# Prompt tiles ranked ahead of the last tile, and the first expert's rows gathered early

## Chip, core and metric

The kernel runs on one core of one Trainium2 chip. The number that counts is the device time of one launch in microseconds (us). Engines are named as the profile names them: PE is the matrix engine, PEld its weight loads, DVE the vector engine, ACT the scalar engine with its function tables, POOL the engine that issues the software DMAs (indirect gathers and scatters among them), SP the engine that only issues DMAs. Each engine runs its own list of instructions strictly in the order in which they are written; between engines there are only semaphores.

## What is computed

One layer of a streaming encoder over 512 prompt tokens and 64 sample tokens, 1024 features each. A mixer (projection, pooling, attention, output projection) gives `x`; then comes a mixture of 16 experts in 4 groups, of which each token uses two. The reference for this part, cut to what matters:

```python
h2 = rmsnorm(x, g_ffn)
g_logits = h2 @ w_group + b_group            # 4 groups
g_idx = argmax(g_logits); g_gate = softmax(g_logits)[g_idx]
e_sel = (h2 @ w_erouter + b_erouter).reshape(B, T, 4, 4)[g_idx]
top_v, top_i = top_k(e_sel, 2)
top_w = softmax(top_v) * g_gate
for e in range(16):                          # dense in the reference
    he = silu(h2 @ w_gate[e]) * (h2 @ w_up[e])
    moe += combine[:, e] * (he @ w_down[e])
y = rmsnorm(x + moe, g_final)
```

## The kernel before

Tokens lie in five tiles: t = 0 to 3 are the prompt (128 rows each), t = 4 is the last tile, the sample (64 rows). The mixer is worked off tile by tile. In its last stage PE projects tile t (`project_out`), DVE adds the residual (`residual`, L1744), PE transposes the result (`transpose_h2`) and computes 20 router logits (`router_logits`, L1041), while DVE and ACT normalise the rows; POOL stores the normalised rows `h2n` to DRAM (`h2_rows`, L646 to L648), from where the experts' rows are gathered later.

Between the mixer and the experts stands the routing, done once for all five tiles:

- DVE compares the logits pairwise and marks each token's two experts (L1805 to L1819, `mask_ready`).
- PE runs filler matmuls, `keep_running(9, 4)` (L1067), then the rank product with a triangular matrix and with ones (L1069 to L1073, `rank_full`), which numbers the tokens of each expert, then `keep_running(5, 4)`.
- DVE makes a one-hot matrix for an expert (`expert_onehot`, L1835); PE multiplies it with token numbers (`slot_tokens`, L1079); DVE turns that into an index column (`to_index`, L1838, `idx_ready`); POOL gathers the rows with it (`gather_h2`, L654). This is done for the first three experts in turn, with fillers between (L1112 to L1117).
- PE transposes the gathered rows of expert 0 (`transpose_rows`, L1092). DVE brings feature chunks 0 to 3 into `xT` (`rows_out`, L1842) and ACT chunks 4 to 7 (L1429). Then the gate and up products start (`gate_up`, L1099).
- Meanwhile DVE computes the token weights and a table (L1858 to L1899, `tab_ready`). In it L1865 signals `gate_in` for the second time. ACT has waited for that since L1422; it then takes an exponential (L1423), loads the table of Silu and runs a one-element Silu (L1424), and only behind these stand L1431 to L1435, its part of expert 0's `xT`.

The expert loop then handles one expert after the other in a ring of four weight buffers: `gate_up`, transposes of the next expert's rows, `down` (L1107), and the list products of a later expert (`slot_lists`, L1086). The order on each engine is written by hand; nothing is scheduled by a planner. After the first expert's list work DVE also runs `count_overflow` (L1903 to L1929). SP loads weights: `load_down(0)`, `load_up(2)` once the mixer's last product is done (L521), `load_down(2)` after the first gather has landed (L526), expert 3 after the second (L528).

## Time and profile before

| | us |
|---|---|
| median of 3 runs (lowest, highest) | 470.04 (469.01, 470.77) |
| the profiled execution's own time | 473.08 |
| its span, first to last instruction | 471.2 |
| mixer and routing, until the first gate product of expert 0 | 268.1 |
| experts, until the last instruction | 203.1 |
| PE busy, DVE busy, ACT busy, POOL busy | 438.6, 230.6, 150.4, 108.9 |
| mean granted PE clock, as a share of full speed | 0.963 |

The profile is one execution. A timeline row gives start, duration, engine, line, the operation with the number of instructions merged into it, and in brackets how long the engine had been idle and who ended that. A window row gives an engine's busy time in a stretch and the granted PE clock, 1.00 being 2.4 GHz and 0.50 being 1.2 GHz.

### The profile page before, as it was taken

Reading aid. Unit: us, or ns where it says so; the run is one execution under the profiler, and the core shown is the slowest. Engines: PE = TensorE matmul, PEld = TensorE weight load, DVE = VectorE, ACT = ScalarE, POOL = GpSimd, SP = SyncE. Lnnn points to the kernel's source line nnn. Section 1 sums busy time; section 2 is a strip of 40 time slices with the busy share of each in tenths; the row PEclk is TensorE's granted clock in tenths of the full one; section 3 lists DMA queues with packets and bytes.
Section 4 is the critical chain, followed back from the end, with each engine's and each line's share of the span. In section 5 each row is a group of like instructions: output and inputs, shape, how many; then the busy total and the mean of one; then the engine's idle time right before and its main releaser. Section 6 shows DMA issues by size and latency. Waiting matters only on the chain. (4 is left out here: it accounts for less than half of the span.)

```text
span 471.2 us, 7533 instructions
## 1 busy us (share of the span) xinstructions
PE 438.6 (93%) x2858; PEld 355.5 (75%) x2858; DVE 230.6 (49%) x595; ACT 150.4 (32%) x397; POOL 108.9 (23%) x200
## 2 busy tenths in 40 slices
PE   6899999999999969999998799999999999999960
PEld 3686999988867746888875487888888888888840
DVE  2655233526688976253224836222455555554450
ACT  5465322425567745221113211111222222222240
POOL 2010001100442352200000402222244444444211
PEclk9899999999999958999997999999999999999995
DMA  7851606224000299041116499999999999952110
GB/s 258 277 160 46 213 1 200 79 54 135 1 3 0 106 427 380 7 171 54 71 64 224 157 413 370 346 345 346 354 343 365 312 368 344 363 215 71 62 34 19
DMA packets 32073, 91.39 MB, mean 194 GB/s; under 512 B 11193, under 2 KB 11705, under 8 KB 27942
## 3 DMA queue, kind: packets, MB, share of 16 engines
q1 hardware_dynamic: 20790, 71.97, 41.6%
q0 software_dynamic: 11248, 18.96, 11.3%
q8 instruction: 21, 0.34, 0.3%
q14 instruction: 14, 0.11, 0.1%
HBM read 86.38 MB, written 26.01 MB: 239 GB/s over the span
## 5 line engine op out<-in xcount | busy, mean ns | idle before, releaser
L1099 PE MATMUL ps<-region_p,region_a 128*128 128x128 f32 x512 | 59.0, 276 | 0.0
L1099 PEld LDWEIGHTS ps<-region_p,region_a 128*128 128x128 f32 x512 | 57.9, 192 | 0.5 <-issue 0.5
L772 PE MATMUL ps<-region_a_r,region_w_r 128*128 128x288 f32 x192 | 56.5, 294 | 0.0
L1945 DVE TENSOR_TENSOR region_t<-region_t,ps 128x256 f32<-128x256 f32 x16 | 6.7, 421 | 75.0 <-PE ps L1099 75.0
L770 PE MATMUL ps<-region_a_r,ring_r 128*128 128x288 f32 x128 | 40.6, 317 | 0.0
L771 PE MATMUL ps<-region_a_r,ring_r 128*128 128x288 f32 x128 | 37.7, 295 | 0.0
L1439 ACT ACTIVATE region_t<-ps 128x256 f32<-128x256 f32 x16 | 6.1, 383 | 95.6 <-PE ps L1099 95.6
L772 PEld LDWEIGHTS ps<-region_a_r,region_w_r 128*128 128x128 f32 x192 | 36.1, 188 | 0.0
L1429 ACT ACTIVATE region_p<-ps,gffn_sb 128x128 f32<-128x128 f32 x64 | 18.2, 368 | 51.5 <-PE ps L1092 51.5
L771 PE MATMUL ps<-region_w_r,mix_r 128*128 128x512 f32 (+1 forms) x80 | 31.3, 391 | 0.0
L1099 PE MATMUL ps<-region_p,ring 128*128 128x128 f32 x256 | 29.6, 277 | 1.3 <-DVE region_p L1842 1.3
L1099 PEld LDWEIGHTS ps<-region_p,ring 128*128 128x128 f32 x256 | 28.9, 192 | 1.5 <-DVE region_p L1842 1.5
L1099 PE MATMUL ps<-region_p,region_w 128*128 128x128 f32 x256 | 29.5, 276 | 0.0
L1107 PE MATMUL ps<-region_a,region_t 128*128 128x512 f32 x64 | 28.9, 594 | 0.5 <-DVE region_t L1945 0.5
L1099 PEld LDWEIGHTS ps<-region_p,region_w 128*128 128x128 f32 x256 | 29.0, 192 | 0.5 <-issue 0.5
L770 PEld LDWEIGHTS ps<-region_a_r,ring_r 128*128 128x128 f32 x128 | 24.1, 188 | 6.9 <-issue 3.3
L659 POOL DMA_INDIRECT out_y_prompt<-region_x,lists x12 | 11.9, 991 | 70.3 <-DVE region_x L1968 66.8
L654 POOL DMA_INDIRECT region_x<-h_rows,lists x13 | 13.2, 1018 | 48.0 <-DVE slot_w L1940 45.5
L771 PEld LDWEIGHTS ps<-region_a_r,ring_r 128*128 128x128 f32 x128 | 24.1, 188 | 0.0
L1305 ACT ACTIVATE region_p<-ps,negm 128x128 f32<-128x128 f32 (+4 forms) x40 | 20.7, 527 | 7.5 <-DVE negm L1633 7.4
L1601 DVE TENSOR_SCALAR region_q<-ps 128x288 f32<-128x288 f32 x8 | 3.7, 458 | 39.7 <-PE ps L772 39.7
L1744 DVE TENSOR_TENSOR region_q<-ps,region_q 128x512 f32<-128x512 f32 (+1 forms) x10 | 6.9, 689 | 29.2 <-PE ps L772 27.5
(310 smaller groups left out, 923.3 us busy)
## 6 DMA issues: line engine op xcount, KB each, us to landing
region_a<-in_w_gate SPq DMA_DIRECT2D x8, 1024.0 KB, 7.5
region_a<-in_w_up SPq DMA_DIRECT2D x8, 1024.0 KB, 10.6
region_a<-in_w_down SPq DMA_DIRECT2D x8, 1024.0 KB, 12.4
region_w<-in_w_in SPq DMA_DIRECT2D x2, 2048.0 KB, 10.3
region_w<-in_w_out SPq DMA_DIRECT2D x2, 2048.0 KB, 8.1
ring<-in_w_gate SPq DMA_DIRECT2D x4, 1024.0 KB, 8.7
ring<-in_w_up SPq DMA_DIRECT2D x4, 1024.0 KB, 11.0
ring<-in_w_down SPq DMA_DIRECT2D x4, 1024.0 KB, 12.6
```

The source lines that it names most:

```text
L654: pool.indirect_dma_start(out=dst, out_offset=None, in_=src, in_offset=bass.IndirectOffsetOnAxis(ap=at, axis=0), bounds_check=T - 1, oob_i ...
L659: pool.indirect_dma_start(out=dst, out_offset=bass.IndirectOffsetOnAxis(ap=at, axis=0), in_=src, in_offset=None, bounds_check=n - 1, oob_i ...
L770: pe.matmul(out, lhs_hi, rhs_hi, start=first, stop=False)
L771: pe.matmul(out, lhs_hi, rhs_lo, start=False, stop=False)
L772: return pe.matmul(out, lhs_lo, rhs_hi, start=False, stop=last)
L1099: ins = pe.matmul(ps[:, bank, c * P:(c + 1) * P], w[:, k, c * P:(c + 1) * P], xT[:, b, k, :], start=(k == 0), stop=(k == KC - 1))
L1107: ins = pe.matmul(ps[:, 4 + half, :], heT[:, b, c, :], wd_sb[slot][:, c, half * 512:(half + 1) * 512], start=(c == 0), stop=(c == FC - 1))
L1305: ins = act.activation(prob[0:m, n % 2, c, 0:w], ps[0:m, 2 * (n % 2) + c, 0:w], ACT.Exp, bias=negm[0:m, n % 2, c:c + 1], scale=-1.0, accum ...
L1429: return act.activation(xT[:, b, k, :], ps[:, 1, (k - 4) * P:(k - 3) * P], ACT.Copy, scale=gffn_sb[:, k:k + 1])
L1439: act.activation(gact[:, i % 2], ps[:, 2, 0:FE].rearrange("p (c s) -> p c s", c=FC), ACT.Silu).then_inc(gact_ready, 1)
L1744: dve.tensor_tensor(x2[0:n, t, c], ps[0:n, 2 * (t % 2) + half, :], x2[0:n, t, c], ALU.add).then_inc(x2_ready, 1)
L1945: dve.tensor_tensor(heT[:, i % 2], gact[:, i % 2], ps[:, 3, 0:FE].rearrange("p (c s) -> p c s", c=FC), ALU.mult).then_inc(he_ready, 1)
```

## The change

The prompt's part of the routing is done as soon as the prompt's logits exist, before the last tile's are. The marking becomes a function `choose(lo, hi)`, called for tiles 0 to 3 before the last residual and for tile 4 where the whole was. A short rank product for the prompt tiles, a one-hot of expert 0 over them and its token product stand around the last tile's transposes; an extra index column leads to `gather_first`, which gathers expert 0's prompt rows into a buffer that was set to zero (`xg_first`, half of `yf`). POOL does this ahead of the store of the last tile's rows.

The last tile's rows of expert 0 are not gathered: `first_rows` on PE, in place of the transposes, multiplies the gathered rows with the identity and adds the product of the last tile's rows (still on chip in `h2n`) with a one-hot of 64 rows (`oh_last`). These are 16 plain float32 products in place of 8 transposes. The fillers between the token products are gone. The token products of experts 0 and 1 come behind `first_rows`, that of expert 2 behind the first `gate_up`, where the transposes of the next rows now stand ahead of the lists. ACT now takes chunks 0 to 3 of expert 0 (after the first half of `first_rows`) and DVE chunks 4 to 7 (after the second). On DVE the part from L1858 on comes behind that evacuation, two `to_index` and the one-hot of expert 3. ACT's instructions at L1420 to L1424 stay where they were.

```diff
@@ gpsimd
+            pool.memset(xg_first, 0.0)
...
-            pool.wait_ge(op_full, 2 * NT)
-            pool.wait_ge(h2_stored[0], 48)
-            pool.wait_ge(h2_stored[1], 32)
+            for t in range(PT):
+                store_h2(t)
...
-                pool.wait_ge(idx_ready, i + 1 if i < EARLY else i + EARLY + 1)
+                pool.wait_ge(idx_ready, i + 2 if i < EARLY else i + EARLY + 2)
...
+            def gather_first():
+                pool.wait_ge(tab_made, 1)
+                pool.wait_ge(h2_stored[0], 32)
+                pool.wait_ge(h2_stored[1], 32)
+                pool.wait_ge(idx_ready, 1)
+                rows_in(xg_first, h2_dram[0:N_PROMPT, :], idx[:, EARLY:EARLY + 1], xg_loaded[0], N_PROMPT)
...
+            gather_first()
+            store_h2(PT)
+            pool.wait_ge(op_full, 2 * NT)
+            pool.wait_ge(h2_stored[0], 48)
+            gather_h2(1)
+            gather_acc(0)
+            gather_acc(1)
+            gather_h2(2)
@@ tensor
             project_out(NT - 1, 1, pools)
+            pe.wait_ge(mask_ready, 1)
+            pe.wait_ge(h2T_act, PT)
+            pe.matmul(ps[:, 5, 0:PT * E], tri[:, :], msum_b[:, 0:PT, :].rearrange("p t e -> p (t e)"), start=True, stop=False)
+            for t in range(PT - 1):
+                ins = pe.matmul(...)
+            ins.then_inc(rank_full, 1)
             transpose_h2(NT - 1)
+            pe.wait_ge(early_onehot, 1)
+            for t in range(PT):
+                ins = pe.matmul(ps[:, 6, 0:2], onehot_all[:, 0, t, :], tokv[:, t, :], start=(t == 0), stop=(t == PT - 1))
+            ins.then_inc(idx_full, 1)
             router_logits(NT - 1)
             keep_running(9, 4)
-            pe.wait_ge(mask_ready, 1)
+            pe.wait_ge(mask_ready, 2)
...
-            for i in range(EARLY):
+            def first_rows():
+                src = xg_first.rearrange("p (q k) -> p k q", k=KC)
+                last = h2n[0:N_SAMPLE, PT % 2, :].rearrange("p (q k) -> p k q", k=KC)
+                pe.wait_ge(x2_ready, NT)
+                pe.wait_ge(xg_loaded[0], 16)
+                for half in range(2):
+                    for k in range(4 * half, 4 * half + 4):
+                        pe.matmul(ps[:, half, (k % 4) * P:(k % 4 + 1) * P], src[:, k, :], ident[:, :], start=True, stop=False)
+                        if k == 0:
+                            pe.wait_ge(oh_last_ready, 1)
+                            pe.wait_ge(h2n_ready, NT)
+                        ins = pe.matmul(ps[:, half, (k % 4) * P:(k % 4 + 1) * P], last[:, k, :], oh_last[0:N_SAMPLE, :],
+                                        start=False, stop=True)
+                    ins.then_inc(first_half if half == 0 else xg_transposed, 1)
+            first_rows()
+            for i in range(2):
                 pe.wait_ge(onehot_ready, i + 1)
-                if i >= 2:
-                    pe.wait_ge(idx_ready, i - 1)
+                pe.wait_ge(idx_ready, 1)
                 slot_tokens(i)
-                keep_running((3, 3, 12)[i], 4)
-            pe.wait_ge(x2_ready, NT)
-            pe.wait_ge(xg_loaded[0], 16)
-            transpose_rows(0, xg_transposed)
...
                 gate_up(u, b, gate_full, up_full)
                 if first:
+                    pe.wait_ge(onehot_ready, EARLY)
+                    pe.wait_ge(idx_ready, 2)
+                    slot_tokens(EARLY - 1)
+                if left is None or left >= 1:
+                    pe.wait_ge(xg_loaded[1 - b], it * (8 * RING) + 16 * ((u + 1) // 2 + 1))
+                    transpose_rows(1 - b, xg_transposed)
+                if first:
                     pe.wait_ge(tab_ready, 1)
                     for n in range(2):
                         lists_of(n)
@@ scalar (behind the unchanged L1420 to L1424)
             act.wait_ge(h2T_dve, NT)
-            act.wait_ge(xg_transposed, 1)
-            for k in range(4, KC):
-                ins = rows_out(0, k)
+            act.wait_ge(first_half, 1)
+            for k in range(4):
+                ins = act.activation(xT[:, 0, k, :], ps[:, 0, k * P:(k + 1) * P], ACT.Copy, scale=gffn_sb[:, k:k + 1])
             ins.then_inc(xT_act, 1)
@@ vector
+            choose(0, PT).then_inc(mask_ready, 1)
             residual(NT - 1, 1)
+            dve.wait_ge(rank_full, 1)
+            e0 = expert_at(0)
+            step(dve.scalar_tensor_tensor(rm[:, 0:PT, e0:e0 + 1], ..., ALU.add, ALU.mult))
+            dve.wait_ge(h2_stored[1], 32)
+            dve.tensor_tensor(onehot_all[:, 0, 0:PT], iota_1[:, 0:PT], ..., ALU.is_equal).then_inc(early_onehot, 1)
             h2T_evac(NT - 1)
+            dve.wait_ge(idx_full, 1)
+            dve.tensor_scalar(idx[:, EARLY:EARLY + 1], ps[:, 6, 0:1], ps[:, 6, 1:2], float(NOWHERE), ALU.add, ALU.add).then_inc(idx_ready, 1)
             h2_factor(NT - 1)
...
+            step(choose(PT, NT))
             dve.memset(msum_b[N_SAMPLE:P, NT - 1, :], 0.0).then_inc(mask_ready, 1)
...
-            for i in range(2):
-                expert_onehot(i)
-                dve.wait_ge(idx_full, i + 1)
-                to_index(i).then_inc(idx_ready, 1)
+            dve.tensor_scalar(oh_last[0:N_SAMPLE, :], iota_one[0:N_SAMPLE, :], rm[0:N_SAMPLE, PT, e0:e0 + 1], None,
+                              ALU.is_equal).then_inc(oh_last_ready, 1)
+            dve.tensor_tensor(onehot_all[:, 0, PT:NT], iota_1[:, PT:NT], ..., ALU.is_equal).then_inc(onehot_ready, 1)
+            expert_onehot(1)
             expert_onehot(2)
-            expert_onehot(3)
-            dve.wait_ge(idx_full, EARLY)
-            to_index(EARLY - 1).then_inc(idx_ready, 1)
             step(dve.tensor_copy(rank_sb, ps[:, 5, 0:(NT + 1) * E]))
...
+            dve.wait_ge(xg_transposed, 1)
+            dve.tensor_tensor(xT[:, 0, 4:8, :], ps[:, 1, :].rearrange("p (k s) -> p k s", k=4),
+                              wide(gffn_sb[:, 4:8], [P, 4, P]), ALU.mult).then_inc(xT_dve, 1)
+            for i in range(2):
+                dve.wait_ge(idx_full, i + 2)
+                to_index(i).then_inc(idx_ready, 1)
+            expert_onehot(3)
             for c in range(2):
                 ins = dve.scalar_tensor_tensor(m12[:, c]...)
...
-            dve.wait_ge(h2T_act, NT)
-            dve.wait_ge(xg_transposed, 1)
-            rows_out(0).then_inc(xT_dve, 1)
...
             for i in range(E - 1):
                 he_out(i)
                 if i == 0:
+                    dve.wait_ge(idx_full, EARLY + 1)
+                    to_index(EARLY - 1).then_inc(idx_ready, 1)
+                dve.wait_ge(xg_transposed, i + 2)
+                rows_out((i + 1) % 2).then_inc(xT_dve, 1)
+                if i == 0:
                     lists_out(0)
                     lists_out(1)
-                dve.wait_ge(xg_transposed, i + 2)
-                rows_out((i + 1) % 2).then_inc(xT_dve, 1)
```

## Rows read from the trace of the kernel before

**Rows 1.** The page's first part: busy us, share of the span, instructions.
```profile
PE 438.6 (93%) x2858; PEld 355.5 (75%) x2858; DVE 230.6 (49%) x595; ACT 150.4 (32%) x397; POOL 108.9 (23%) x200
```

**Rows 2.** Timeline of PE, late experts: start, us, engine, line, operation, count.
```profile
351.01 7.39 PE L1099 MATMUL ps<-region_p,region_w 128*128 128x128 f32 x64
362.68 7.39 PE L1099 MATMUL ps<-region_p,ring 128*128 128x128 f32 x64
```

**Rows 3.** Timeline, all engines, from the prompt's last logits to the first gather.
```profile
245.80 1.05 PE L1041 MATMUL ps<-wr,region_v 128*128 128x20 f32 x8
...
249.69 0.68 DVE L1744 TENSOR_TENSOR region_q<-ps,region_q 64x512 f32<-64x512 f32 x1 [2.29 <-PE ps L772]
...
253.78 4.02 PE L828 MATMUL ps<-ones 128*128 128x512 bf16 x9
...
254.21 0.29 DVE L1808 TENSOR_TENSOR region_k<-region_k 128x75 f32<-128x75 f32 x1
...
255.91 0.24 DVE L1817 SCALAR_TENSOR_TENSOR region_k<-region_k 128x80 bf16<-128x80 f32 x1
...
257.59 0.29 PE L1069 MATMUL ps<-region_k,tri 128*128 128x96 bf16 x1
...
257.93 1.76 PE L828 MATMUL ps<-ones 128*128 128x512 bf16 x5
...
258.39 0.83 DVE L1835 TENSOR_TENSOR region_v<-iota_one,rm 128x640 bf16<-128x640 f32 x1
...
259.83 0.22 DVE L1838 TENSOR_SCALAR idx<-ps 128x1 int32<-128x1 f32 x1 [0.61 <-PE ps L1079]
...
261.02 1.14 POOL L654 DMA_INDIRECT region_x<-h_rows,idx  x1 [5.93 <-DVE idx L1838]
```

**Rows 4.** Timeline, all engines, from the token weights to expert 0's first product.
```profile
263.18 0.39 DVE L1859 SCALAR_TENSOR_TENSOR region_k<-region_k 128x80 f32<-128x80 f32 x2
...
264.61 0.21 ACT L1423 ACTIVATE region_k<-region_k 128x5 f32<-128x5 f32 x1 [7.66 <-DVE region_k L1865]
264.83 1.28 ACT L1424 ACT_TABLE_LOAD   x1
...
265.64 1.13 PE L1092 MATMUL ps<-ident,region_x 128*128 128x128 f32 x8 [0.58 <-DMA region_x<-h_rows,idx]
...
266.13 0.20 ACT L1424 ACTIVATE warm<-gmix_sb 128x1 f32<-128x1 f32 x1
...
266.87 1.14 ACT L1429 ACTIVATE region_p<-ps,gffn_sb 128x128 f32<-128x128 f32 x4 [0.54 <-PE ps L1092]
266.98 0.81 DVE L1842 TENSOR_TENSOR region_p<-ps,gffn_sb 128x512 f32<-128x512 f32 x1
...
268.11 7.38 PE L1099 MATMUL ps<-region_p,ring 128*128 128x128 f32 x64 [1.34 <-DVE region_p L1842]
...
270.40 0.35 DVE L1899 CAST region_q<-region_k 128x80 bf16<-128x80 f32 x1
```

**Rows 5.** Timeline, the down product of expert 0.
```profile
276.55 3.60 PE L1107 MATMUL ps<-ring,region_t 128*128 128x512 f32 x8
```

**Rows 6.** Windows: length, busy us of PE, PEld, DVE, ACT, POOL, then granted clock.
```profile
13.00:14.00 1.00, 0.86 (x3) 0.54 (x3) 1.00 (x4) 0.25 (x1) 0.00 (x0) 0.62 0.99 324
...
16.00:17.00 1.00, 1.00 (x9) 1.00 (x7) 0.00 (x0) 0.00 (x0) 0.00 (x0) 0.67 0.93 289
...
252.00:253.00 1.00, 0.93 (x10) 0.96 (x11) 0.79 (x6) 0.29 (x1) 0.00 (x0) 0.59 1.01 418
...
259.00:260.00 1.00, 1.00 (x10) 0.52 (x9) 0.39 (x3) 0.00 (x0) 0.00 (x0) 1.00 0.00 0
```

**Rows 7.** DMA issues, 253 to 255 us: tensor, queue, KB, us to landing.
```profile
h_rows<-region_v POOLq DMA_DIRECT2D x1, 256.0 KB, 4.3
```

**Rows 8.** DMA issues, 267 to 274 us, the third gather of rows.
```profile
region_x<-h_rows,idx POOLq DMA_INDIRECT x1, 9.8
```

**Rows 9.** Timeline of POOL, its first store of normalised rows.
```profile
204.41 0.60 POOL L648 DMA_DIRECT2D h_rows<-region_v  x1 [11.24 <-DVE region_v L1758]
```

More of the change, by code:

```diff
@@ L1128, in lists_of @@
                     pe.wait_ge(onehot_ready, i + n + 1)
-                    pe.wait_ge(idx_ready, i + n + (2 if first else EARLY - 1))
+                    pe.wait_ge(idx_ready, i + n + EARLY + (1 if first and n == 0 else 0))
                     slot_lists((u + n) % RING * EPG + it + (u + n) // RING, (u + n) % RING)
@@ L1139, in expert @@
                         lists_of(n)
-                if left is None or left >= 1:
-                    pe.wait_ge(xg_loaded[1 - b], it * (8 * RING) + 16 * ((u + 1) // 2 + 1))
-                    transpose_rows(1 - b, xg_transposed)
                 pe.wait_ge(he_ready, i + 1)
@@ L1790, in _ @@
                                    wide(rs[:, 0, 0:PT], [P, PT, NL]), ALU.mult))
-            dve.tensor_tensor(prompt_lg, prompt_lg, bias[:, :].unsqueeze(1).to_broadcast([P, PT, NL]), ALU.add)
-            residual(NT - 1, 1)
+            step(dve.tensor_tensor(prompt_lg, prompt_lg, bias[:, :].unsqueeze(1).to_broadcast([P, PT, NL]), ALU.add))
+            quads = lg.rearrange("p t (q j) -> p (t q) j", j=EPG)
+            place_e = place[:, :, 1:G + 1, :]
+            of_group = wide(g1h, T44)
@@ new lines, in _, with choose @@
+            iota_t = iota_row[:, :].unsqueeze(1).to_broadcast([P, NT, P])
+            iota_1 = iota_one[:, :].unsqueeze(1).to_broadcast([P, NT, P])
+            def choose(lo, hi):
+                r = slice(lo * (G + 1), hi * (G + 1))
+                for s in range(1, EPG):
+                    n = EPG - s
+                    dve.tensor_tensor(beats[:, r, EPG * s:EPG * s + (EPG + 1) * (n - 1) + 1:EPG + 1],
+                                      quads[:, r, 0:n], quads[:, r, s:EPG], ALU.is_ge)
+                    ins = dve.tensor_tensor(beats[:, r, s:s + (EPG + 1) * (n - 1) + 1:EPG + 1],
+                                            quads[:, r, s:EPG], quads[:, r, 0:n], ALU.is_gt)
+                step(ins)
+                step(dve.tensor_reduce(place[:, lo:hi].rearrange("p t q j -> p (t q j)"),
+                                       beats[:, r, :].rearrange("p q (j i) -> p (q j) i", i=EPG), X, ALU.add))
+                step(dve.tensor_scalar(g1h[:, lo:hi, :], place[:, lo:hi, 0, :], 1.0, None, ALU.is_lt))
+                return dve.scalar_tensor_tensor(msum_b[:, lo:hi, :].rearrange("p t (g j) -> p t g j", g=G), place_e[:, lo:hi], 2.0,
+                                                of_group[:, lo:hi], ALU.is_lt, ALU.mult)
```

54 lines of the change are left out of this document (23 added, 31 removed).

## The prediction

> **What bounds the kernel now.** I read the page first: PE is busy 438.6 us, 93% of the span [rows 1], so either PE's work shrinks or one of its few idle spans does. In the expert loop one gate-up product follows the other at a distance of 11.67 us [rows 2], with no idle time in its rows: the loop is PE's own work, and a change ahead of it shifts it as a whole. So what counts is when expert 0's first product starts, 268.11, and what its neighbourhood costs after that. The timeline between the mixer and that product [rows 3, 4] shows a chain that hops between engines. The last residual ends at 250.37. The last tile is transposed, routed and marked, and the marks are ready at about 256.2. PE however stands in nine fillers until 257.59 and only then does the rank product. DVE's one-hot starts at 258.39, the index is ready at 260.05, POOL starts the gather at 261.02, and the rows are there at 265.64. Transposes take 1.13, the two evacuations are done by 268.01, and the product starts at 268.11. The gather, from the index to the landed rows, is 5.6 us of this and is what the change wants to hide.
>
> **Ahead of the gather.** The prompt's logits are complete at 246.85 [rows 3]. Scaling and bias are two DVE instructions, some 0.5 us. The marking took from 254.21 to 256.15, 1.94 us for five tiles; for four I take the same. It ends at 249.4, before the residual that started at 249.69, so it costs nothing; if it were 1 us longer, it would delay that residual by 0.7. PE's short rank product (four small products, about 0.4 by the whole one, 257.59 to 258.1) falls into the idle span from 249.65 to 250.4 that the residual leaves. The one-hot over four tiles is at most the 0.83 of five and lies beside the last tile's transposes. Its token product comes while DVE evacuates those. The index column needs one 0.22 instruction on DVE and is ready at about 252.2. POOL took 0.97 from index to issue: the gather is issued at 253.2. POOL's store of the last tile (L648) is queued behind it by about 1 us, and only a later gather waits for that store. The memset of the empty rows stands ahead of POOL's first store, where POOL was idle for 11.24 us [rows 9]; anything up to that is free. The extra DVE instruction pushes the last tile's factor by 0.2 to 0.3, hidden under router products that PE ends at 253.8.
>
> **When the rows land.** Without other traffic the trace has 4.62 us from issue to use, which gives 257.8. But SP has just issued three transfers, and the last tile's store, issued at 254.5, took 4.3 us to land [rows 7]. The same for the gather gives 257.5 from its issue; a gather issued amid weight loads took 9.8 [rows 8] and would land at 263.0. I take 259.5: that is where the store landed (258.8) plus as much again as a second small transfer behind it. PE can't use them sooner anyway, since nine fillers still hold the whole rank product to 257.59 and five more end near 259.6 [rows 3]. The shorter marking of the last tile (0.6 saved) ends under the nine fillers too: worth nothing. So `first_rows` starts at 259.6, bounds 257.6 and 263.0.
>
> **The new product.** 16 plain float32 products: the 32 products of a gate-up appear as 64 instructions in 7.38 us [rows 4], so 16 are 32 instructions of 0.115, 3.7 us, in place of 1.13 for the transposes. The small one-hots it needs from DVE start at 258.4 and are done before. `first_rows` ends at 263.3. Had nothing else stood in the way, DVE's 0.81 would let the first gate product start at 264.2, 3.9 us earlier than now.
>
> **What stands in the way.** ACT has to bring four of the eight chunks, and its four copies are queued behind L1422 to L1424: wait for the second `gate_in`, exponential, table load, one Silu. That signal comes from DVE's L1865, and L1865 now comes behind DVE's wait for the end of `first_rows`. Before, this part ran while the gather was under way and was over at 266.33, before the transposes ended. Now it is a chain of its own, step by step from 263.3: wake 0.1; evacuation 0.75 (0.81 in its row, 0.7 in later ones); two `to_index` 0.45; the one-hot of expert 3, 0.83; from L1859 to the signal 1.43 (263.18 to the exponential at 264.61); exponential 0.22; table load 1.30 to the next start; one-element Silu 0.22; four copies 1.14; wake 0.1 [rows 4]. That is 6.5 us, so the first gate product starts at 269.8, 1.7 later than now. PE has two token products in that time and then waits for about 6 us. DVE itself is done with its other work at about 260.8 (four one-hots and a copy behind the rank product at 258.1) and only waits until 263.3, some 2.5 us in which that chain could have run.
>
> The row of the load shows it at 264.83 and the next activation at 266.13, 0.02 behind its 1.28 [rows 4]. The Trainium skill (ScalarE: Activation LUTs, What ACT_TABLE_LOAD costs) adds a drain of about 1.38 us to each switch, 2.66 in all; on this chain that would make the sum 1.4 us longer, and the trace shows no such drain around this load.
>
> **PE's clock after the wait.** The clock fell to 0.50 twice in places like this: between 13 and 14 us, after PE had idled through most of the three us before, and between 252 and 253, after the gaps that start at 249.65 [rows 6]. A wait of 6 us, from 263.8 to 269.8, is longer than either gap, so I expect the first gate-up to start at half clock. It came back between 16 and 17 after dense work from 12.8, 3.9 us, and at 259.0 after fillers from 253.78, 5.2 us [rows 3, 6]. At half clock a gate-up advances half as fast, so the loss is half of that: 2.0 to 2.6. I take 2.0, from the first, because there too dense products follow the idle time at once. The lower bound is 0, if the clock doesn't fall.
>
> **Inside expert 0.** Before, 1.06 us lay between the end of gate-up (275.49) and the first down product (276.55) [rows 4, 5]. Now a token product (0.2 to 0.3) comes ahead of the transposes, and the lists come last and wait for DVE's third `to_index`, which stands behind its product with the gate; that wait ends before the transposes do. I take 0.3. DVE's table chain ended at 270.75; moved behind ACT's exponential by 2.1 us (266.9 against 264.8) it ends at about 272.5, under a gate-up that lasts beyond 277. Expert 1's rows are gathered from about 265.4 and land near 270, also under it. Expert 2's gather now waits for the third index, in DVE's list after the gate-up, so about 11 us are left until its transposes; 9.8 was the longest landing here, so it fits, with 1 us to spare. SP's load of expert 3 starts with the second gather's landing, some 3 us later than before; it isn't needed for 30 us.
>
> **Sum.** 1.7 (start) + 0.3 + 2.0 (clock) = 4.0. The profiled execution, 473.08, would become 477.1. It was 3.0 above the median of the runs; against the median, 470.04, the sum gives 474.0, 0.9% slower.
>
> **Rivals.** (a) The clock stays up or is back within an instant: 1.7 + 0.3, 472.0. For it: PE idled for 0.58 and 1.34 us just before expert 0, and yet its gate-up took 7.38, as later ones do [rows 2, 4]. Against: the wait is four times the longer of these. (b) The early rows pay: ACT's exponential is served early enough that only `first_rows` counts. The gate product starts at 264.2, so -3.9 + 0.3, 466.4. It decides on whether L1865 runs before 263.3 - 1.9 = 261.4; against it speaks the order written on DVE, where the wait for `first_rows` comes first. (c) The gather is late. It shares its time with two 1 MB loads and a 256 KB store, and everything behind shifts with it: landing at 263.0 [rows 8] adds 3.4, half of that 1.7; a late gather for expert 2 adds up to 1 more. With 2.6 for the clock this gives 476.3 to 478. (d) ACT drains around its load. By the nearest row, a time as long again as the load, 1.28: 475.3. The page named above has 1.38 for it.
>
> **How the numbers follow.** Forecast 0.57 (474.0, by itself 472.6 to 475.5), (a) 0.20, (b) 0.06, (c) 0.13, (d) 0.04. The range leaves out (b) and the far half of (c), which is about 0.12, and the low edge of (a): 471.3 to 477.2. Half a per cent, 2.35 us, is about what a measurement can tell from no change. (a) lies within it mostly, and a small part of the forecast does; (b) is the faster side. Faster 0.07, same 0.22, slower 0.71.
>
> **What would show it.** Right: `first_rows` at about 259.6 with 32 instructions in 3.7 us; on ACT the second exponential near 266.7, released by DVE L1865, and its first copies after 268.4 with their input ready since 261.5; PE idle for some 6 us and then the first gate product, released by ACT and not by DVE; windows at 0.50 behind that; later experts again 11.67 apart. Wrong: a first gate product released by DVE near 264 (rival b); a wait of PE for the gather (c); a clock of 1.00 through 270 (a). The largest risk is the size of the clock's term, since it depends on when the clock falls and returns.

## The result and the profile after

| | before | after |
|---|---|---|
| median (lowest, highest), 10 runs of each | 470.37 (468.15, 472.30) | 483.47 (481.23, 486.22) |
| the profiled execution's own time, its span | 473.08, 471.2 | 484.53, 482.7 |
| PE busy | 438.6 | 446.7 |
| mean granted PE clock | 0.963 | 0.944 |

The ratio is 1.0287 with a 95% interval of 1.0257 to 1.0318: the changed kernel is 13.1 us slower by the medians, 12.1 to 15.0 by the interval. Ratios here and below leave out a run that is over 1.5% above the fastest of its kernel, and they are not exactly the quotients of the medians. The prediction had 474.0, 4 us slower, and a range up to 477.2. The sign was right and the size was not.

The page of the kernel after, first its busy line, then from its costliest groups the four gate-ups from the buffer `ring`, of which expert 0's has an idle span ahead of it:

```profile
PE 446.7 (93%) x2872; PEld 363.7 (75%) x2872; DVE 232.0 (48%) x608; ACT 150.5 (31%) x397; POOL 109.6 (23%) x201
...
L1129 PE MATMUL ps<-region_p,ring 128*128 128x128 f32 x256 | 32.1, 290 | 5.6 <-issue 5.6
```

PE is busy for 8 us more than in [rows 1], at the same share: most of the loss counts as work of PE, not as idle time. The 5.6 us are the wait for ACT. The timeline of the kernel after shows both (PE's steps from the fillers to the first gate-up, and what DVE, ACT and POOL do around them; L1129 is the gate-up product, L1150 and L1154 are the two products of `first_rows`):

```profile
248.00 0.68 DVE L1790 TENSOR_TENSOR region_q<-ps,region_q 64x512 f32<-64x512 f32 x1 [0.48 <-PE ps L790]
...
251.40 1.13 POOL L659 DMA_INDIRECT region_x<-h_rows,idx  x1 [15.40 <-DVE idx L1871]
...
256.14 1.87 PE L846 MATMUL ps<-ones 128*128 128x512 bf16 x5
...
258.10 0.71 PE L1150 MATMUL ps<-ident,region_x 128*128 128x128 f32 x2
258.74 0.74 PE L1154 MATMUL ps<-region_q,region_v 64*128 64x128 f32 x2
...
269.26 0.84 PE L1154 MATMUL ps<-region_q,region_v 64*128 64x128 f32 x2
270.04 0.42 PE L1109 MATMUL ps<-tokv,region_v 128*128 128x2 bf16 x10
270.21 0.69 DVE L1915 TENSOR_TENSOR region_p<-ps,gffn_sb 128x512 f32<-128x512 f32 x1 [11.49 <-PE ps L1154]
...
273.21 0.21 ACT L1469 ACTIVATE region_k<-region_k 128x5 f32<-128x5 f32 x1 [18.66 <-DVE region_k L1929]
...
273.44 1.28 ACT L1470 ACT_TABLE_LOAD   x1
...
274.73 0.20 ACT L1470 ACTIVATE warm<-gmix_sb 128x1 f32<-128x1 f32 x1
...
274.84 1.12 ACT L1480 ACTIVATE region_p<-ps,gffn_sb 128x128 f32<-128x128 f32 x4
...
276.06 9.90 PE L1129 MATMUL ps<-region_p,ring 128*128 128x128 f32 x64 [5.60 <-issue]
```

`first_rows` runs without a gap from 258.10 to 270.1, 12.0 us where the prediction had 3.7. Behind it stands the chain that the prediction described, and the gate product follows ACT's fourth copy.

Executions differ early in the mixer, far ahead of the part that was changed (the last section says how), so I measure from the start of the last tile's residual, R: 249.69 before [rows 3], 248.00 after. From R to the first gate product it was 18.42 us and is 28.06, 9.64 more. From there to expert 1's gate product it was 12.13 [rows 2, 4] and is 14.87 (it starts at 290.93), 2.74 more; 2.52 of that is the gate-up, 9.90 against 7.38. The experts after that are 11.67 apart as before, but for one late wait for gathered rows:

```profile
408.36 7.39 PE L1129 MATMUL ps<-region_p,region_w 128*128 128x128 f32 x64
416.20 1.16 PE L1122 MATMUL ps<-ident,region_x 128*128 128x128 f32 x8 [0.45 <-DMA region_x<-h_rows,lists]
420.76 7.39 PE L1129 MATMUL ps<-region_p,ring 128*128 128x128 f32 x64
```

This distance is 12.40, 0.73 more. The sum, 9.64 + 2.74 + 0.73 = 13.11, is what the last gate-up is later relative to R (194.32 before, 207.42 after), and it is close to the 13.1 us of the medians; that both agree to a tenth is chance, since the interval is 3 us wide.

The windows of the kernel after (for each stretch the busy time and number of instructions of PE, PEld, DVE, ACT and POOL, then PE's granted clock, the DMA share and GB/s) hold something that the prediction did not have:

```profile
260.00:261.00 1.00, 1.00 (x4) 0.80 (x4) 0.00 (x0) 0.00 (x0) 0.00 (x0) 0.94 0.99 410
261.00:262.00 1.00, 1.00 (x4) 0.78 (x4) 0.00 (x0) 0.00 (x0) 0.00 (x0) 0.50 1.06 434
...
280.00:281.00 1.00, 1.00 (x7) 1.00 (x6) 0.00 (x0) 0.00 (x0) 0.00 (x0) 0.50 0.93 352
281.00:282.00 1.00, 1.00 (x9) 1.00 (x9) 0.00 (x0) 0.00 (x0) 0.00 (x0) 0.82 1.03 410
282.00:283.00 1.00, 1.00 (x11) 1.00 (x10) 0.00 (x0) 0.38 (x1) 0.00 (x0) 1.00 1.02 426
```

The clock falls at 261, in the midst of `first_rows` and not in the wait behind it, while PE is recorded as busy throughout. It is back 5.3 us into the gate-up. How much of the time the weight loads take doesn't tell the two stretches apart: PEld is busy for 0.80 where the clock falls and for 1.00 in the gate-up, where it rises and stays.

### The profile page after: what moved, and what is told of

Read it like the earlier page. It is cut to its first block and busy times, and to the rows that moved or that the text cites. A ratio compares the mean times of both kernels' runs of the same rounds, so it can differ in the third digit from the quotient of the medians.

```text
span 482.7 us, 7583 instructions
## 1 busy us (share of the span) xinstructions
PE 446.7 (93%) x2872; PEld 363.7 (75%) x2872; DVE 232.0 (48%) x608; ACT 150.5 (31%) x397; POOL 109.6 (23%) x201
## 5 line engine op out<-in xcount | busy, mean ns | idle before, releaser
L1129 PE MATMUL ps<-region_p,region_a 128*128 128x128 f32 x512 | 59.0, 276 | 0.0
L1129 PEld LDWEIGHTS ps<-region_p,region_a 128*128 128x128 f32 x512 | 57.9, 192 | 0.5 <-issue 0.5
L1129 PE MATMUL ps<-region_p,ring 128*128 128x128 f32 x256 | 32.1, 290 | 5.6 <-issue 5.6
L1129 PEld LDWEIGHTS ps<-region_p,ring 128*128 128x128 f32 x256 | 31.4, 206 | 5.7 <-issue 5.7
L1475 ACT ACTIVATE region_p<-ps,gffn_sb 128x128 f32<-128x128 f32 x60 | 17.1, 368 | 51.4 <-PE ps L1122 51.4
L1129 PE MATMUL ps<-region_p,region_w 128*128 128x128 f32 x256 | 29.5, 276 | 0.0
L1129 PEld LDWEIGHTS ps<-region_p,region_w 128*128 128x128 f32 x256 | 29.0, 192 | 0.5 <-issue 0.5
L1137 PEld LDWEIGHTS ps<-region_a,region_t 128*128 128x128 f32 x64 | 11.5, 190 | 11.9 <-issue 11.5
```

The source lines that it names most:

```text
L1129: ins = pe.matmul(ps[:, bank, c * P:(c + 1) * P], w[:, k, c * P:(c + 1) * P], xT[:, b, k, :], start=(k == 0), stop=(k == KC - 1))
L1137: ins = pe.matmul(ps[:, 4 + half, :], heT[:, b, c, :], wd_sb[slot][:, c, half * 512:(half + 1) * 512], start=(c == 0), stop=(c == FC - 1))
L1475: return act.activation(xT[:, b, k, :], ps[:, 1, (k - 4) * P:(k - 3) * P], ACT.Copy, scale=gffn_sb[:, k:k + 1])
```

## The experiments

Theory: the 8.3 us lie in how the products of `first_rows` are written, and two things in them are unlike the gate-up from which they were priced. The stationary operand is read at every eighth element (32 bytes apart), and operands of 128 and of 64 rows alternate. Rivals: only one of the two counts; or neither does, and the products are slow because the clock falls or because the early gather and its traffic disturb them. The second question was whether the wait for ACT and the clock cost what the prediction said. All comparisons are with the kernel before, run on the same chip.

**Neighbouring features, order kept.** Both products read 128 neighbouring features in place of every eighth.

```diff
-                src = xg_first.rearrange("p (q k) -> p k q", k=KC)
-                last = h2n[0:N_SAMPLE, PT % 2, :].rearrange("p (q k) -> p k q", k=KC)
+                src = xg_first.rearrange("p (k q) -> p k q", k=KC)
+                last = h2n[0:N_SAMPLE, PT % 2, :].rearrange("p (k q) -> p k q", k=KC)
```

> The changed kernel, but first_rows takes 128 neighbouring features of a row as its stationary operand instead of every eighth one, in both of its products; expert 0 then gets its features in the wrong order, so this part of the computation is altered. Everything else is as in the changed kernel. Theory S (the weight load of a plain float32 product is slow when it reads every eighth element): the 32 instructions take 0.12 us each, 3.7 to 4.0 us in all instead of 12.0, and the time falls by about 8 to some 475.4. Theory R (what is slow is to alternate between stationary operands of 128 and of 64 rows): nothing changes, 12 us and 483.5.

Measured: 479.75 against 471.45, ratio 1.0174 (1.0103 to 1.0245), which is neither of the two times expected. `first_rows` takes 9.4 us. An instruction takes 0.207 us while the clock is up (12 of them from 257.57 to 260.05), where the changed kernel has 0.33 (8 from 258.10 to 260.75), and 0.36 once it has fallen.

**Products grouped, stride kept.** Four products with the identity, then four with the last tile's one-hot, in each half.

```diff
-                        pe.matmul(ps[:, half, (k % 4) * P:(k % 4 + 1) * P], src[:, k, :], ident[:, :], start=True, stop=False)
-                        if k == 0:
-                            pe.wait_ge(oh_last_ready, 1)
-                            pe.wait_ge(h2n_ready, NT)
+                        pe.matmul(ps[:, half, (k % 4) * P:(k % 4 + 1) * P], src[:, k, :], ident[:, :], start=(k % 4 == 0), stop=False)
+                    if half == 0:
+                        pe.wait_ge(oh_last_ready, 1)
+                        pe.wait_ge(h2n_ready, NT)
+                    for k in range(4 * half, 4 * half + 4):
                         ins = pe.matmul(ps[:, half, (k % 4) * P:(k % 4 + 1) * P], last[:, k, :], oh_last[0:N_SAMPLE, :],
-                                        start=False, stop=True)
+                                        start=False, stop=(k % 4 == 3))
```

> The changed kernel with the order inside first_rows changed: in each half the four identity products come first and then the four products with the last tile's rows, so the number of rows of the stationary operand changes 3 times instead of 15. Theory R: the 32 instructions take some 4.5 us, the time falls by about 7.5 to 476. Theory S: 12 us as before, 483.5.

Measured: 479.99 against 471.45, ratio 1.018 (1.0133 to 1.0227), again between the two. The timeline of this kernel:

```profile
259.33 2.14 PE L1150 MATMUL ps<-ident,region_x 128*128 128x128 f32 x8
261.40 2.16 PE L1155 MATMUL ps<-region_q,region_v 64*128 64x128 f32 x8
263.49 2.17 PE L1150 MATMUL ps<-ident,region_x 128*128 128x128 f32 x8
265.59 2.28 PE L1155 MATMUL ps<-region_q,region_v 64*128 64x128 f32 x8
```

The first 24 instructions take 6.26 us, 0.26 each, whether they have 128 rows or 64.

**Both together:** the edits of the two kernels above in one.

> Both edits of the first two runs together: neighbouring features as the stationary operand, and four identity products ahead of four products with the last tile's rows (expert 0's features are in the wrong order). Additive theory (strided reading costs about 0.13 us per instruction and alternating the row count about 0.09, on top of 0.115): the 32 instructions take 0.12 each, 3.8 us, and the time is about 475.5, 4 above the kernel before, all of it the wait for ACT and the clock. Rival (one cause, and each edit only moved it): 0.2 us or more each, and 479 again.

Measured: 477.33 against 470.58, ratio 1.0135 (1.0094 to 1.0176), 6.8 above the kernel before where 4 was expected: besides 0.135 in place of 0.12 us, the gate-up takes 10.23. Its timeline:

```profile
259.57 1.13 PE L1150 MATMUL ps<-ident,region_x 128*128 128x128 f32 x8
260.63 1.16 PE L1155 MATMUL ps<-region_q,region_v 64*128 64x128 f32 x8
261.72 1.16 PE L1150 MATMUL ps<-ident,region_x 128*128 128x128 f32 x8
262.81 1.15 PE L1155 MATMUL ps<-region_q,region_v 64*128 64x128 f32 x8
...
269.91 10.23 PE L1129 MATMUL ps<-region_p,ring 128*128 128x128 f32 x64 [5.61 <-issue]
```

24 instructions in 3.24 us are 0.135 each, and `first_rows` takes 4.4 us. That makes a square of four kernels, all in instructions at full clock:

| us for one instruction | alternating | grouped |
|---|---|---|
| every eighth element | 0.33 | 0.26 |
| neighbouring elements | 0.207 | 0.135 |

The stride costs 0.125 in both columns and the alternation 0.07 in both rows. Both count, and they add. What is left, 0.135, is near the 0.115 of the estimate. The weight loads show the first: by the view of one line, L1150's and L1154's take 324 and 321 ns (median) in the changed kernel, and 192 and 188 ns with neighbouring elements.

```profile
L1150 PEld LDWEIGHTS ps<-ident,region_x x16: 312/324/339, 258.1 to 268.7; 128*128 128x128 f32 x16
L1154 PEld LDWEIGHTS ps<-region_q,region_v x16: 308/321/336, 258.7 to 269.5; 64*128 64x128 f32 x16
```

```profile
L1150 PEld LDWEIGHTS ps<-ident,region_x x16: 186/192/193, 259.5 to 262.5; 128*128 128x128 f32 x16
```

(Above the changed kernel, below the kernel with both edits; the columns are shortest, median, longest in ns.) The stride alone doesn't make a load slow. The transposes of the kernel before read their stationary operand at every eighth element too, and their loads take 188:

```profile
L1092 PEld LDWEIGHTS ps<-ident,region_x x128: 184/188/208, 265.6 to 440.4; 128*128 128x128 f32 x128
```

It is the stride in a plain float32 product that costs 0.125. The alternation doesn't lengthen the recorded loads, since in the grouped kernel with the stride they have 335 and 332. So that the alternating order costs 0.07 is shown, and how is not: the edit that groups the products changes at once how often the number of rows, the moving operand and the written part of PSUM (the memory that PE writes its products to) change.

The Trainium skill says of SBUF (Advanced Engine Details and Errata, SBUF Cachelines) that accesses which each touch another 16-byte line pay a penalty, and 32 bytes apart each one does. The plain products agree with that (324 against 192 ns) and the transposes don't (188 ns with the same stride), so the rule alone doesn't explain the loads. The Trainium skill also gives a load's time by its columns alone (TensorE: Matmul & The Clock Gate, LDWEIGHTS), by its formula an estimate of 107 ns for 128; here the same 128 columns took 192 or 324 ns in plain float32 products, by the stride.

**The last tile's rows left out.** Only the 8 products with the identity remain, so the last tile's tokens are missing from expert 0.

```diff
+                pe.wait_ge(oh_last_ready, 1)
+                pe.wait_ge(h2n_ready, NT)
...
-                        pe.matmul(ps[:, half, (k % 4) * P:(k % 4 + 1) * P], src[:, k, :], ident[:, :], start=True, stop=False)
...
-                        ins = pe.matmul(ps[:, half, (k % 4) * P:(k % 4 + 1) * P], last[:, k, :], oh_last[0:N_SAMPLE, :],
-                                        start=False, stop=True)
+                        ins = pe.matmul(ps[:, half, (k % 4) * P:(k % 4 + 1) * P], src[:, k, :], ident[:, :], start=True, stop=True)
```

> The changed kernel without the products of the last tile's rows in first_rows: expert 0 lacks the last tile's tokens. Theory S: 16 instructions at 0.33 to 0.39 us, 5.4 to 6.2 us, half of before; the time falls by about 6 to 477.5. Theory R: 16 instructions at 0.12, 1.9 us; the time falls by about 10 to 473.5.

Measured: 475.63 against 471.45, ratio 1.0084 (1.0058 to 1.011). Both theories missed: 16 instructions take 3.85 us, 0.24 each, near the 0.26 of the grouped kernel, which also has strided operands of one kind behind each other. Here `first_rows` happens to take nearly the 3.7 us that I had predicted for all of it, and by the medians this kernel is 4.2 slower than the one before (2.7 to 5.2 by the interval), where the prediction had 4.0. In its profile, counted from R, the last gate-up is 3.0 later, and its gate-up takes 8.81, so the match supports the other terms only to about 1 us.

**ACT's copies first.** ACT brings its four chunks before it waits for the gates, exponential and table load.

```diff
-            act.wait_ge(gate_in, 2)
-            act.activation(rt1[:, 3, :], rt1[:, 3, :], ACT.Exp).then_inc(gate_exp, 1)
-            act.activation(warm[:, 1:2], gmix_sb[:, 0:1], ACT.Silu)
...
             ins.then_inc(xT_act, 1)
+            act.wait_ge(gate_in, 2)
+            act.activation(rt1[:, 3, :], rt1[:, 3, :], ACT.Exp).then_inc(gate_exp, 1)
+            act.activation(warm[:, 1:2], gmix_sb[:, 0:1], ACT.Silu)
```

> The changed kernel with ACT's four copies of expert 0's rows moved ahead of the wait for the second gate_in, the exponential and the Silu table load. Theory Q (the first gate product waits for ACT's queue, as the prediction said): it is then released by DVE's evacuation, about 0.8 us behind first_rows instead of 5.9; the time falls by about 5 to 478.5, and the first gate-up still starts at half clock. Rival: something else is late by about as much (the Silu table, the token table, the next rows), and less than 2 us of it is seen.

Measured: 479.6 against 471.45, ratio 1.0176 (1.0117 to 1.0235), as expected 5 us better than the changed kernel against their own runs of before. Its timeline, behind a `first_rows` that ends at 270.1 here too:

```profile
270.11 0.69 DVE L1916 TENSOR_TENSOR region_p<-ps,gffn_sb 128x512 f32<-128x512 f32 x1 [14.19 <-PE ps L1154]
270.86 10.05 PE L1129 MATMUL ps<-region_p,ring 128*128 128x128 f32 x64 [0.49 <-DVE region_p L1916]
```

The gate product is now released by DVE, 0.8 behind the end of `first_rows` where it was 6.0: the wait was ACT's order, 5 us of it from R (23.05 against 28.06). The gate-up still takes 10.05. The wait is gone and the clock is down all the same: here it fell at about 259, in `first_rows`, ahead of which PE had waited 3.2 us for the gathered rows.

**Twelve fillers in the wait,** behind the two token products.

```diff
                 slot_tokens(i)
+            keep_running(12, 4)
```

> The changed kernel with 12 filler matmuls of 512 columns behind the token products, where PE waits 5.6 us for ACT. Clock theory: the fillers bring the clock back before or soon after the first gate-up starts; it takes about 7.5 to 8.5 us instead of 9.9 and the time falls by 1.5 to 2.5. Rival (the slow first gate-up is due to something else, such as the weight load of its operands beside the DMA traffic): 9.9 us again and no change, or up to 1 us slower where the fillers outlast the wait.

Measured: 480.78 against 470.58, ratio 1.0207 (1.0166 to 1.0249), 2.9 us better than the changed kernel against their own runs of before, each of these two differences being known to 1.5 to 2 us.

```profile
272.15 4.77 PE L846 MATMUL ps<-ones 128*128 128x512 bf16 x12
...
277.89 7.38 PE L1129 MATMUL ps<-region_p,ring 128*128 128x128 f32 x64 [0.97 <-issue]
```

The gate-up is back at its 7.38 and the start is not earlier (R to gate 28.25). So the longer gate-up is the clock, 2.5 us in the profile, and the time gained agrees with that within its interval.

**Transposes, and a last tile laid out by chunks.** The products with the identity become one-pass transposes as before the change. ACT makes a second copy of the last tile's rows in chunk order, padded with zeros to 128 rows, so that its product reads neighbouring elements.

```diff
-                        pe.matmul(ps[:, half, (k % 4) * P:(k % 4 + 1) * P], src[:, k, :], ident[:, :], start=True, stop=False)
+                        pe.matmul(ps[:, half, (k % 4) * P:(k % 4 + 1) * P], src[:, k, :], ident[:, :], start=True, stop=False, is_transpose=True)
...
-                        ins = pe.matmul(ps[:, half, (k % 4) * P:(k % 4 + 1) * P], last[:, k, :], oh_last[0:N_SAMPLE, :],
+                        ins = pe.matmul(ps[:, half, (k % 4) * P:(k % 4 + 1) * P], last[:, k, :], oh_last[:, :],
...
+            act.activation(last_kq[0:N_SAMPLE], x2[0:N_SAMPLE, PT, :].rearrange("p (q k) -> p k q", k=KC), ACT.Copy,
+                           scale=rs[0:N_SAMPLE, 0, PT:NT]).then_inc(h2n_ready, 1)
```

> The changed kernel with first_rows' identity products as one-pass transposes, as in the kernel before, and the last tile's rows taken from a second copy that ACT writes in feature-chunk order and that is filled up with zero rows to 128, so that nothing is strided in a plain product and no row count alternates. ACT's order is left. Additive theory: 24 instructions, 3.0 us instead of 12.0; the time falls to about 475, no better than 474, since the chain through DVE, the exponential and the table load (5.9 us) and the clock's fall remain. Rival (the product was all that was wrong): the first gate product is early and the time is 470 or less.

Measured: 475.74 against 470.58, ratio 1.0116 (1.0075 to 1.0157), close to the 475 expected. Two of the eight chunks in its timeline:

```profile
259.67 0.27 PE L1153 MATMUL ps<-ident,region_x 128*128 128x128 f32 x1
259.78 0.39 PE L1158 MATMUL ps<-region_q,region_x 128*128 128x128 f32 x2
260.00 0.27 PE L1153 MATMUL ps<-ident,region_x 128*128 128x128 f32 x1
260.11 0.39 PE L1158 MATMUL ps<-region_q,region_x 128*128 128x128 f32 x2
...
268.11 9.51 PE L1132 MATMUL ps<-region_p,ring 128*128 128x128 f32 x64 [5.72 <-issue]
```

A chunk takes 0.333 and all of `first_rows` 2.9. These 3 instructions alternate too, between a transpose and a product, with the same moving operands and the same places in PSUM as in the changed kernel, but both have 128 rows, and each takes 0.11. So alternating alone is not what costs. That 128 and 64 rows alternate fits all rows, but it isn't isolated, since here the plain product became a transpose as well. ACT's chain (5.72) and the clock (9.51) remain, as expected of an edit that touches neither.

**Everything together:** the transposes, ACT's copies first, and DVE's chain up to the gates ahead of its wait for `first_rows`.

```diff
-            dve.wait_ge(xg_transposed, 1)
-            dve.tensor_tensor(xT[:, 0, 4:8, :], ps[:, 1, :].rearrange("p (k s) -> p k s", k=4),
-                              wide(gffn_sb[:, 4:8], [P, 4, P]), ALU.mult).then_inc(xT_dve, 1)
-            for i in range(2):
-                dve.wait_ge(idx_full, i + 2)
-                to_index(i).then_inc(idx_ready, 1)
-            expert_onehot(3)
...
             dve.tensor_reduce(rt1[:, 3, :], diff12, X, ALU.add).then_inc(gate_in, 1)
+            dve.wait_ge(xg_transposed, 1)
...
+            expert_onehot(3)
             dve.wait_ge(gate_exp, 2)
```

> The transposing version with both queues mended: ACT's four copies ahead of the wait for the second gate_in, and on DVE the part up to the second gate_in ahead of the wait for first_rows. Theory: the first gate product is released by DVE 0.8 us behind a first_rows of 3 us, about 4 us earlier than in the kernel before, its gate-up starts at full clock, and the time is 467.5 (466 to 469), faster than the kernel before. Rival: the gather lands late (in two of the runs PE waited 1.7 and 3.2 us for it) or the clock falls ahead of the gate-up, and the time is 470 or more.

Measured: 470.41 against 470.58, ratio 0.9987 (0.9964 to 1.001): no difference. That is the time of the rival, but not for its reasons: PE did wait 1.7 us for the first gather, and yet the loop begins early and at full clock:

```profile
263.13 7.41 PE L1132 MATMUL ps<-region_p,ring 128*128 128x128 f32 x64 [0.55 <-DVE region_p L1931]
...
377.50 1.16 PE L1125 MATMUL ps<-ident,region_x 128*128 128x128 f32 x8 [0.51 <-DMA region_x<-h_rows,lists]
...
390.32 1.16 PE L1125 MATMUL ps<-ident,region_x 128*128 128x128 f32 x8 [0.87 <-DMA region_x<-h_rows,lists]
...
402.74 1.16 PE L1125 MATMUL ps<-ident,region_x 128*128 128x128 f32 x8 [0.47 <-DMA region_x<-h_rows,lists]
```

From R to the gate product it is 13.79 us, 4.6 less than before. At the last gate-up 1.7 is left. Three late waits for gathered rows stretch three distances from 11.67 to 12.46, 12.82 and 12.42, which gives back 2.7, and 0.2 more goes inside expert 0. The DMA engines are at a share of 0.90 to 0.92 from 300 to 400 us, and the weight load for expert 3 was not issued earlier than before (268.13 against 267.37), since it waits for the second gather, and that still came behind `first_rows`. So PE had gained a lead on a stream of transfers that had not. (Counted from R this profile ends 1.7 us earlier than that of the kernel before, where the medians show 0.2, with 1.7 gained to 0.5 lost as the interval. Such a distance and a median can differ by 2 us, the last kernels too.)

Three kernels tested that, each the last one with one more edit. **Second gather earlier:** the two token products and their indices stand ahead of `first_rows`.

```diff
-            first_rows()
             for i in range(2):
                 pe.wait_ge(onehot_ready, i + 1)
                 pe.wait_ge(idx_ready, 1)
                 slot_tokens(i)
+            first_rows()
...
             expert_onehot(1)
+            for i in range(2):
+                dve.wait_ge(idx_full, i + 2)
+                to_index(i).then_inc(idx_ready, 1)
             expert_onehot(2)
```

> The mended kernel (e8_all) with the token products of experts 0 and 1 ahead of first_rows and their two indices ahead of DVE's other work, so that the second gather, and with it the load of expert 3 that waits for it, starts some 4 us earlier. In e8_all the expert loop began 5.0 us earlier than in the kernel before, but PE waited three times for gathered rows late in the loop (0.5, 0.9 and 0.5 us idle, 2.7 us of lost distance), and the median was only 0.2 better. Theory L (the loop runs close to the limit of the DMA engines; PE started earlier, the stream of weights didn't, so the backlog eats the gain): the weight stream starts earlier, fewer such waits, the time falls to 467 to 468.5. Rival (the late waits are unrelated to the start, and the gain is lost elsewhere, in the mixer or by chance): 470, as before the edit.

Measured: 468.37 against 470.13, ratio 0.9957 (0.9931 to 0.9983). The load is issued at 265.49, and no wait for gathered rows is left in PE's waits; from R, the last gate-up is 3.9 earlier than before. The medians have 1.8 of that, 0.8 to 3.2 by the interval, which overlaps with that of the kernel without this edit.

**Load earlier:** the load of expert 3 doesn't wait for the second gather.

```diff
-            sp.wait_ge(xg_loaded[1], 16)
```

> The mended kernel (e8_all) with the load of expert 3 no longer waiting for the second gather: 3 MB start at about 260 instead of 268. Theory L: the weight stream is ahead by up to 8 us, the late waits vanish and the time falls to 466 to 468.5, unless the second gather, now amid 4 MB of weights, lands later than the end of the first gate-up (270.5) and holds PE there, which would show as a wait of the second transposes. Rival: no change, 470.

Measured: 468.87, ratio 0.9971 (0.9947 to 0.9995), just above the 466 to 468.5 expected. The load is issued at 259.98 and the late waits are gone, but the second gather now shares its time with it, and PE waits at the second transposes:

```profile
PE ps L1124 <- DMA region_x<-h_rows,idx: 1.4, 1, 1.4
```

**Both.**

> Both edits, e10's early second gather and e11's load of expert 3 that doesn't wait for it. Theory L: no late waits and no wait at the second transposes, 465.5 to 467.5, the best of the three. Rival: the three are the same within a microsecond at 470.

Measured: 468.26, ratio 0.9939 (0.9912 to 0.9967), above the 465.5 to 467.5 expected. It is faster than both kernels, than the one before by 1.9 us (1.6 to 4.1 by the interval, less than 1%) and than the changed one by about 15. It is not told apart from the kernel with the second gather alone (468.37). What the three profiles agree in is that no late wait is left. The longest time from issue to landing of a gather for the loop (issued from 340 to 412 us) was 16.3 us in the kernel of the late waits and 14.7, 12.9 and 9.1 in these three, so the earlier stream is shown; how much of the time it is worth is known only as the intervals give it.

## Why the prediction was right and wrong

**The step that failed** is the price of the new product: "16 plain float32 products: the 32 products of a gate-up appear as 64 instructions in 7.38 us [rows 4], so 16 are 32 instructions of 0.115, 3.7 us". The count was right, 32 instructions. The duration of each was 0.33 at full clock and 0.386 at half, 12.0 us in all. Of the 8.3 us that were missed, the square of experiments puts 32 x 0.125 = 4.0 on the stride, 32 x 0.07 = 2.2 on the alternating order, 32 x 0.02 = 0.6 on what is left over 0.115, and 24 x 0.056 = 1.3 on the clock that fell inside; that is 8.2 of 8.3 before rounding. The row that I took as price has neighbouring elements in its stationary operand. The code of `first_rows` shows every eighth. The transposes of before, 1.13 us [rows 4], have that same stride and could seem to say that it is cheap. But they are one instruction each, of 0.14 us, and a plain float32 product with the stride is two, of 0.26 even when grouped.

It was also the only new operation of the kernel, and it had no bounds. The range took in the gather, the clock and the drain, and not the one price that came from an operation with another layout.

**Start of `first_rows`:** right. 10.10 us from R against 9.91 predicted. The marking of four tiles was over before the residual (which waited 0.48 for PE, as it must), the rank product lay in the gap behind it, and the gather was issued at 251.40, 3.4 from R (3.5 predicted).

**What stands in the way of the gate product:** right in kind and size. From the end of `first_rows` it took 5.96 us; 6.5 was predicted. ACT's exponential was released by DVE's L1929 (the signal called L1865 in the kernel before), and PE waited 5.60. ACT's copies first took 5 us of it away.

**The clock:** right in kind, 2.5 instead of 2.0, and wrong in its cause. I had it fall in the wait for ACT. It fell at 261, while PE was recorded as busy, and stayed down through the wait. Where `first_rows` was short (4.4, 2.9 and 3.9 us) and the wait stayed, the clock fell within the wait and the gate-up took 10.23, 9.51 and 8.81, so the wait alone is enough too.

**Inside expert 0:** 0.2 where 0.3 was predicted. **The gathers:** one wait of 0.45 at the fourth to last expert, 0.73 in its distance; rival (c) had put up to 1 us on a late gather, though for expert 2. That one took 10.9 us and did not hold PE. The prediction called 9.8 the longest landing here; in the loop of the kernel before, gathers took 8.2 to 14.3.

**The rivals:** (a) fell with the clock, and (b) with ACT's order; the last tests show what it would have needed. (d), the drain at ACT's load, fell by its row: the load starts at 273.44, lasts 1.28, and the next activation starts at 273.44 + 1.29. The drain that the Trainium skill adds (ScalarE: Activation LUTs, What ACT_TABLE_LOAD costs) isn't there. Nor is it where ACT had work right up to the load: in the kernel after, an activation ends at 252.68, a table load starts at 252.70, and the next activation at 253.99.

**The sum by the measured terms:** the predicted 4.0, +0.2 for the start, +8.3 for the product, -0.5 for the chain, +0.5 for the clock, -0.1 inside expert 0, +0.7 for the late gather: 13.1. Two side sums of the prediction are off by its own rows, without effect on the total: the table chain moves by 2.3 and not 2.1 (266.9 against 264.6) and would end at 273.0, and for rival (b) L1865 would have to be over by 261.2, since 2.9 us of ACT's work follow it before 264.1.

## What to carry to other kernels

Price a new product by a row that agrees in everything: operand layout of the stationary side, rows, data type and what runs between; where no row agrees, bound the price by the nearest ones on both sides, and let the range take it in. If a wait is moved in front of a chain on one engine, follow everything queued behind it on the next; one change of order on ACT was worth 5 us here. And where the loop runs beside transfers at a share of over 0.9, an earlier start of PE pays only if the transfers start earlier with it.

## What was not expected of the hardware

A plain float32 product whose stationary operand is read 32 bytes apart took 0.26 us per instruction against 0.135 with neighbouring elements, and its weight load 321 to 335 ns against 192. One-pass transposes with the same stride took 0.14 us and 188 ns. Halving the clock changed the strided, alternating product little: 0.33 became 0.386. The order that alternates stationary operands of 128 and of 64 rows cost 0.07 us for each instruction, with or without the stride.

A busy PE can lose its clock. It fell to 0.50 with PE recorded busy for 1.00 of each microsecond, 2.8 us into `first_rows` in the changed kernel, 1.6 us in that with ACT's copies first, where PE had idled for 3.2 us just before, and 6.3 us in the grouped one with the stride. Why stays open: no run separates what PE does in these stretches from what it did before them.

And the mixer has two lengths. In the thirteen profiled executions R lies at 247.3 to 248.0 five times and at 249.3 to 249.7 eight times. The windows of the kernel before show the longer form, those of the kernel after the shorter, both with the same program in that stretch:

```profile
12.00:15.00 3.00, 2.40 (x7) 1.53 (x6) 2.44 (x6) 1.25 (x3) 0.00 (x0) 0.71 0.91 310
15.00:18.00 3.00, 3.00 (x16) 2.52 (x15) 0.15 (x1) 0.77 (x2) 0.00 (x0) 0.72 0.92 266
```

```profile
12.00:15.00 3.00, 2.48 (x13) 2.00 (x14) 2.11 (x5) 0.85 (x2) 0.00 (x0) 1.00 0.99 356
15.00:18.00 3.00, 3.00 (x16) 2.51 (x15) 2.06 (x4) 2.42 (x5) 0.00 (x0) 1.00 0.92 277
```

In one PE's clock falls near 13 us and is back near 17, and R is 1.7 us later; in the other it stays. That fall is not the whole of it: the kernel with ACT's copies first has it too (0.77 and 0.66 in these two windows), and yet its R is 247.81. Why an execution takes one form or the other, no run shows. So one profile can't be held against another by its span to better than 2 us, and one profiled execution is no measure of a median: it is why the distances here are counted from R. The shorter form isn't always a gain. In the last kernel it let the first gather be issued at 250.72, the rows were used from 257.32, PE waited 2.4 us for them, the clock fell in that wait, and `first_rows` took 5.4 us in place of 2.9. Its span, 466.9, is that of the kernel with the second gather alone, 467.0, whose mixer was 2 us longer.
